# Inverse roots of the row norms on VectorE alone, in the two output stages of a decoder trunk

**Trace summary.** One profiled execution on the slowest core, in us unless ns is written; L12 is line 12 of the kernel. 1 busy time (PEld: TensorE's weight loads), 2 busy tenths in 40 slices (PEclk: granted clock), 3 DMA queues, 4 the chain that ended last, 5 costly groups with the idle time before them and its releaser, 6 DMA issues. The chain is left out here.

```text
span 2864.1 us, 39445 instructions
## 1 busy us (share of the span) xinstructions
PE 2717.9 (95%) x14124; PEld 2351.9 (82%) x14124; DVE 1189.8 (42%) x2209; ACT 973.7 (34%) x2163; POOL 449.0 (16%) x330
## 2 busy tenths in 40 slices
PE   6999999999799799999989999989999987899997
PEld 5999999999777568888858888877888867788884
DVE  7311111111243355555564554554444433455552
ACT  6211111111155434444443443343333333233332
POOL 1010110101012211111111111111111110233331
PEclk9999999999999999999999999999999985999999
DMA  4232323322455431111131111131111116433330
GB/s 155 85 103 70 109 95 106 103 70 95 142 189 174 139 130 49 41 40 41 63 104 43 48 48 41 46 120 51 60 59 59 50 37 210 170 133 133 134 119 31
DMA packets 128411, 264.49 MB, mean 92 GB/s; under 512 B 14125, under 2 KB 81541, under 8 KB 126794
## 3 DMA queue, kind: packets, MB, share of 16 engines
q1 hardware_dynamic: 122138, 219.41, 23.3%
q10 hardware_dynamic: 6192, 44.01, 4.8%
HBM read 198.21 MB, written 109.19 MB: 107 GB/s over the span
## 5 line engine op out<-in xcount | busy, mean ns | idle before, releaser
L1070 PE MATMUL g_proj<-g_w_hi,g_ht_hi 128*128 128x512 f32 (+1 forms) x1224 | 509.2, 416 | 19.7 <-DVE g_w_lo L1385 19.4
L1072 PE MATMUL g_proj<-g_w_hi,g_ht_lo 128*128 128x512 f32 (+1 forms) x1224 | 485.5, 397 | 0.0
L1071 PE MATMUL g_proj<-g_w_lo,g_ht_hi 128*128 128x512 f32 (+1 forms) x1224 | 485.1, 396 | 0.0
L249 PE MATMUL a_pair<-a_ht_hi,a_w_hi 128*128 128x412 f32 (+1 forms) x1280 | 448.9, 351 | 2.0 <-DVE a_ht_lo L409 2.0
L251 PE MATMUL a_pair<-a_ht_hi,a_w_lo 128*128 128x412 f32 (+1 forms) x1280 | 448.1, 350 | 0.0
L250 PE MATMUL a_pair<-a_ht_lo,a_w_hi 128*128 128x412 f32 (+1 forms) x1280 | 448.0, 350 | 0.0
L1070 PEld LDWEIGHTS g_proj<-g_w_hi,g_ht_hi 128*128 128x128 f32 (+1 forms) x1224 | 223.5, 183 | 72.9 <-DVE g_w_lo L1385 14.2
L1072 PEld LDWEIGHTS g_proj<-g_w_hi,g_ht_lo 128*128 128x128 f32 (+1 forms) x1224 | 223.1, 182 | 64.1 <-issue 3.2
L1071 PEld LDWEIGHTS g_proj<-g_w_lo,g_ht_hi 128*128 128x128 f32 (+1 forms) x1224 | 224.1, 183 | 49.5 <-issue 2.4
L249 PEld LDWEIGHTS a_pair<-a_ht_hi,a_w_hi 128*128 128x128 f32 x1280 | 241.6, 189 | 3.0 <-DVE a_ht_lo L409 2.4
L250 PEld LDWEIGHTS a_pair<-a_ht_lo,a_w_hi 128*128 128x128 f32 x1280 | 241.4, 189 | 1.0
(11 more groups left out here) (222 smaller groups left out, 4924.6 us busy)
## 6 DMA issues: line engine op xcount, KB each, us to landing
out_cache_kv_g_sample<-cache_kv_g ACTq DMA_DIRECT2D x72, 410.0 KB, 3.5
scratch_partial<-g_part SPq DMA_DIRECT2D x48, 520.0 KB, 2.9
d_part<-scratch_partial SPq DMA_DIRECT2D x48, 520.0 KB, 4.6
g_tok<-scratch_hn_rows SPq DMA_DIRECT2D x48, 512.0 KB
a_w_raw<-a_w_in SPq DMA_DIRECT2D x32, 512.0 KB, 5.4
a_x<-x_prompt SPq DMA_DIRECT2D x16, 512.0 KB, 3.5
b_y_raw<-scratch_y_t SPq DMA_DIRECT2D x16, 512.0 KB, 4.3
b_x<-x_prompt SPq DMA_DIRECT2D x16, 512.0 KB
```

The costliest lines, as they stand in the source:

```text
L249: nc.tensor.matmul(out, hi, ht_hi[:, k, cols], start=(k == 0), stop=False)
L1070: nc.tensor.matmul(out, hi, w_hi[:, k, cols], start=(k == 0), stop=False)
L1071: nc.tensor.matmul(out, hi, w_lo[:, k, cols], start=False, stop=False)
L1072: last = nc.tensor.matmul(out, lo, w_hi[:, k, cols], start=False, stop=(k == KT - 1))
```

**Timings so far.**

| | before |
|---|---|
| time, median of 3 runs (lowest to highest) | 2865.52 us (2865.38 to 2869.56) |
| span of the profiled execution | 2864.1 us |
| busy: TensorE, VectorE, ScalarE | 95%, 42%, 34% |
| first output stage: start of b_hn of t0, t1, t13, t16 | 812.70, 822.61, 965.45, 995.20 us |
| the same stage: distance between matmul starts while TensorE runs without a wait | about 0.226 us, 48 matmuls a tile |
| the same stage: ACT_TABLE_LOAD ahead of the squares (L646) and of Sqrt (L649) | 7 and 7, 1283 ns each, both in the loop's first tile |
| b_h on GpSimd beside b_y_lo on VectorE, and alone | 3.39 us, 2.39 us |
| b_out waited for b_y_lo | 9.1 us in all, 5 times, longest 2.3 us |
| last stage, t16: start of Sqrt, start of d_normed, start of the last store | 2856.12, 2857.48, 2861.30 us |
| last stage, t15: start of the table load ahead of Sqrt (1.28 us), start of d_normed | 2836.94, 2839.66 us |
| last stage, TensorE's only wait longer than a matmul: for d_normed of t15 | 5.4 us |

**Reference program.**

```python
def rms_norm(x, g):
    x32 = x.astype(jnp.float32)
    y = x32 * lax.rsqrt(jnp.mean(x32 * x32, axis=-1, keepdims=True) + EPS)
    return (y * g.astype(jnp.float32)).astype(x.dtype)

# layer 0, output:  x = x + rms_norm((y * silu(z)) @ w_out, g_post)
# layer 1, output:  x = x + rms_norm(merge_groups(res, z, w_out), g_post)
# and the keys, values and queries of layer 1 read rms_norm(x, ...)
```

**Patch.**

`reciprocal_root` (six VectorE instructions behind ScalarE's Sqrt) is replaced in the two output stages by `inverse_root`: thirteen VectorE instructions on one number a row, nearly all waiting for the one before. ScalarE's two Sqrt a tile in the first stage and one in the last are gone, and with them the tile of eps. The first stage of the kernel keeps `reciprocal_root`.

```diff
+def inverse_root(dve, done, before, square_sum, mean, work, root):
+    nc = dve.bass
+    nc.vector.tensor_scalar(mean, square_sum, 1.0 / D, EPS, ALU.mult, ALU.add).then_inc(done, 1)
+    dve.wait_ge(done, before + 1)
+    nc.vector.tensor_scalar(work.bitcast(I32), mean.bitcast(I32), 1, None, ALU.logical_shift_right).then_inc(done, 1)
+    dve.wait_ge(done, before + 2)
+    nc.vector.tensor_scalar(root.bitcast(I32), work.bitcast(I32), -1.0, MAGIC, ALU.mult, ALU.add).then_inc(done, 1)
+    for step, offset in enumerate((-3.0, -12.0, -768.0)):
+        at = before + 3 + 3 * step
+        dve.wait_ge(done, at)
+        nc.vector.tensor_tensor(work, root, root, ALU.mult).then_inc(done, 1)
+        dve.wait_ge(done, at + 1)
+        nc.vector.tensor_tensor(work, work, mean, ALU.mult).then_inc(done, 1)
+        dve.wait_ge(done, at + 2)
+        nc.vector.scalar_tensor_tensor(out=root, in0=work, scalar=offset, in1=root, op0=ALU.add, op1=ALU.mult)\
+          .then_inc(done, 1)
+    dve.wait_ge(done, before + 12)
+    nc.vector.tensor_scalar(root, root, -1.0 / 8192.0, None, ALU.mult).then_inc(done, 1)
+ROOT_STEPS = 13
...
# first output stage, ScalarE
-                act.wait_ge(s_square, 2 * t + 1)
-                nc.scalar.activation(stat[u][0:n, 1:2], stat[u][0:n, 0:1], ACT.Sqrt, scale=1.0 / D,
-                                     bias=eps[0:n, :]).then_inc(s_root, 1)
...
-                act.wait_ge(s_square, 2 * t + 2)
-                nc.scalar.activation(stat[u][0:n, 4:5], stat[u][0:n, 3:4], ACT.Sqrt, scale=1.0 / D,
-                                     bias=eps[0:n, :]).then_inc(s_root, 1)
-                act.wait_ge(s_rstd, 12 * t + 12)
+                act.wait_ge(s_rstd, ROOT_STEPS * (2 * t + 2))
...
# first output stage, VectorE (the second norm likewise)
-                dve.wait_ge(s_root, 2 * t + 1)
-                reciprocal_root(dve, s_rstd, 12 * t, stat[u][0:n, 0:1], stat[u][0:n, 1:2],
-                                scratch[0:n, :], stat[u][0:n, 2:3])
+                dve.wait_ge(s_square, 2 * t + 1)
+                inverse_root(dve, s_rstd, 2 * ROOT_STEPS * t, stat[u][0:n, 0:1], stat[u][0:n, 1:2],
+                             scratch[0:n, 0:1], stat[u][0:n, 2:3])
...
# last stage, ScalarE
-                act.wait_ge(s_square, t + 1)
-                nc.scalar.activation(stat[0:n, 1:2], stat[0:n, 0:1], ACT.Sqrt, scale=1.0 / D,
-                                     bias=eps[0:n, :]).then_inc(s_root, 1)
...
# last stage, VectorE
-                dve.wait_ge(s_root, t + 1)
-                reciprocal_root(dve, s_rstd, 6 * t, stat[0:n, 0:1], stat[0:n, 1:2], scratch[0:n, :], stat[0:n, 2:3])
+                dve.wait_ge(s_square, t + 1)
+                if above(t, 1):
+                    dve.wait_ge(s_normed, t)
+                inverse_root(dve, s_rstd, ROOT_STEPS * t, stat[0:n, 0:1], stat[0:n, 1:2], scratch[0:n, 0:1], stat[0:n, 2:3])
```

More of the change, by code:

```diff
@@ L52, in reciprocal_root @@
     nc.vector.tensor_tensor(out, r, e, ALU.mult).then_inc(done, 1)
+MAGIC = float(0x5F3759DF)
+I32 = mybir.dt.int32
+def inverse_root(dve, done, before, square_sum, mean, work, root):
[17 more added lines that the diff above has]
+ROOT_STEPS = 13
 def conv_projection_phase(nc, x_prompt, x_sample, state_conv, norm_pre, w_in, w_conv,
@@ L521, in conv_output_phase @@
         gain = sb("b_gain", [P, D])
-        eps = sb("b_eps", [P, 1])
         stat = [sb(f"b_stat{b}", [P, 6]) for b in range(2)]
-        scratch = sb("b_scratch", [P, 3])
+        scratch = sb("b_scratch", [P, 1])
         out_ps = [ctx.enter_context(nc.psum_tensor(f"b_out{b}", [P, D], F32)) for b in range(2)]
@@ L529, in conv_output_phase @@
         s_gain = sem("b_gain_landed")
-        s_eps = sem("b_eps_ready")
         s_wraw = [sem(f"b_w_landed{b}") for b in range(RAW)]
@@ L539, in conv_output_phase @@
         s_square = sem("b_squares")
-        s_root = sem("b_roots")
         s_rstd = sem("b_rstd_steps")
@@ L664, in _ @@
             y_high(0, 0, 0)
-            act.wait_ge(s_eps, 1)
             for k in range(KT):
@@ L686, in norms @@
                 n = NS if isinstance(t, int) and t == NT else P
-                dve.wait_ge(s_root, 2 * t + 1)
-                reciprocal_root(dve, s_rstd, 12 * t, stat[u][0:n, 0:1], stat[u][0:n, 1:2],
-                                scratch[0:n, :], stat[u][0:n, 2:3])
+                dve.wait_ge(s_square, 2 * t + 1)
+                inverse_root(dve, s_rstd, 2 * ROOT_STEPS * t, stat[u][0:n, 0:1], stat[u][0:n, 1:2],
+                             scratch[0:n, 0:1], stat[u][0:n, 2:3])
                 if isinstance(t, int) and t == 0:
                     dve.wait_ge(s_gain, 16)
-                dve.wait_ge(s_rstd, 12 * t + 6)
+                dve.wait_ge(s_rstd, ROOT_STEPS * (2 * t + 1))
                 nc.vector.scalar_tensor_tensor(out=normed[0:n, :], in0=out_ps[u][0:n, :],
@@ L697, in norms @@
                     y_low(t + 2, u)
[L698 to L702, removed]
+                dve.wait_ge(s_square, 2 * t + 2)
+                inverse_root(dve, s_rstd, ROOT_STEPS * (2 * t + 1), stat[u][0:n, 3:4], stat[u][0:n, 4:5],
+                             scratch[0:n, 0:1], stat[u][0:n, 5:6])
             y_low(0, 0)
@@ L1855, in attention_output_phase @@
         small = sb("small", [P, 3, HEADS])
-        eps = sb("eps", [P, 1])
         stat = sb("stat", [P, 3])
-        scratch = sb("scratch", [P, 3])
+        scratch = sb("scratch", [P, 1])
         ident = sb("ident", [P, P])
@@ L1867, in attention_output_phase @@
         s_ident = sem("ident_ready")
-        s_eps = sem("eps_ready")
         s_tok = [sem(f"tok_landed{b}") for b in range(2)]
@@ L1883, in attention_output_phase @@
         s_square = sem("squares")
-        s_root = sem("roots")
         s_rstd = sem("rstd_steps")
@@ L2049, in root @@
                 if above(t, 1):
-                    act.wait_ge(s_rstd, 6 * t)
+                    act.wait_ge(s_rstd, ROOT_STEPS * t)
                 nc.scalar.activation(square[0:n, :], out_ps[0:n, :], ACT.Square,
                                      accum_out=stat[0:n, 0:1]).then_inc(s_square, 1)
-                act.wait_ge(s_square, t + 1)
-                nc.scalar.activation(stat[0:n, 1:2], stat[0:n, 0:1], ACT.Sqrt, scale=1.0 / D,
-                                     bias=eps[0:n, :]).then_inc(s_root, 1)
             def weights(t):
@@ L2102, in normalise @@
                 n = height(t)
-                dve.wait_ge(s_root, t + 1)
-                reciprocal_root(dve, s_rstd, 6 * t, stat[0:n, 0:1], stat[0:n, 1:2], scratch[0:n, :], stat[0:n, 2:3])
+                dve.wait_ge(s_square, t + 1)
+                if above(t, 1):
+                    dve.wait_ge(s_normed, t)
+                inverse_root(dve, s_rstd, ROOT_STEPS * t, stat[0:n, 0:1], stat[0:n, 1:2], scratch[0:n, 0:1], stat[0:n, 2:3])
                 if above(t, 1):
                     dve.wait_ge(s_y, t)
-                dve.wait_ge(s_rstd, 6 * t + 6)
+                dve.wait_ge(s_rstd, ROOT_STEPS * (t + 1))
                 nc.vector.scalar_tensor_tensor(out=normed[0:n, :], in0=out_ps[0:n, :], scalar=stat[0:n, 2:3],
@@ L2162, in step @@
                     low(token_job(t + 2), ht_hi, ht_lo, height(t + 2))
-            nc.vector.memset(eps[:], EPS).then_inc(s_eps, 1)
             low(0, ht_hi, ht_lo, P)
```

**Estimate beforehand.** The prediction took the loop from one b_hn to the next in the first output stage as the bound; +10 (t1 to t13), +7 (t14 to t16), about 2 (t0, t1) and +1.2 us (end) made about +20: 2885.5 us, between 2874 and 2895.

**Outcome.** New time over old: 1.0052, so slower.

The changed kernel takes 2882.62 us (median of 4 runs, 2880.26 to 2885.82), the kernel before, run beside it, 2867.03 us (4 runs, 2865.38 to 2869.56). The ratio is 1.0052 with a 95% interval of 1.0038 to 1.0067: slower, by 15.6 us.

The account below looks back on a forecast made before the run.

Parts of the forecast that it names:

- The bound: First output stage: TensorE, 95% busy, is not the bound; the path from one b_hn to the next is a loop.
- The root's price: Both output stages: thirteen steps and handovers take about 2.55 us against 1.36 before, +1.19 us a root, +2.38 a tile.
- The table loads: First output stage: all fourteen table loads should go, 2.57 us a pair of tiles.
- The step that missed: First output stage, t1 to t13: 12.7 us a tile against 11.9 before, so +10 us.
- GpSimd's 1.0 us delay beside b_y_lo: First output stage: up to 1.0 us more a tile, above 12.36 us where GpSimd's b_h is undisturbed.
- the 24.4 us a pair: First output stage before: a tile with two table loads takes 13.72 us and its neighbour 10.65 us.
- t14 to t16: +7 us: First output stage, last three tiles: no load to lose, so 3 x 2.38 = +7 us.
- t0 and t1 add about 2 us: First output stage, first two tiles: together about 2 us more.
- The last stage: Last output stage: TensorE covers the norm except at t15 (2.72 us becomes about 2.6) and t16, +1.2 us on the end.
- The way to the other side: First output stage: longer roots hide in input waits, removed loads (18 us) outweigh the rest; 2864 us; within 0.2% had chance 0.11.
- The way to more time: High side: a table load may stay at the loop's head, seven times 1.28 us; no separate chance given.

**Why the prediction was right, and where its sum was off.**

The main cause: in the first output stage each of the two roots of a tile lies on a loop that ScalarE's order closes, from one tile's b_hn to the next tile's squares and on to its b_hn. Thirteen dependent VectorE steps in place of Sqrt and five put 1.14 us on each root; taking one Newton step out of both roots gave back 18.5 us of the kernel's time, and adding one cost another 18.5 us, nearly the steps' full length in all 34 roots (0.58 us x 34 = 19.7 us). The kernel is slower by only 15.6 us, because the change gave back time on the same loop. From t1's to t13's b_hn 24 roots of 1.14 us are 27.4 us, and the traces hold against that 16.2 us for the table loads (six tiles, each 2.7 us longer by them than t14's 9.98 us), 3.1 us for the three of these tiles in which b_h was held up by b_y_lo, and 3.9 us for the six tiles between them that waited for their input (10.6 us in the mean): +4.2 us by this sum, +4.0 measured.

The forecast was 2885.5 us, slower, and it came out at 2882.6 us. The difference was forecast at +20 us on a base of 2865.5 us and measured at +15.6 us on 2867.0 us; that the base came out 1.5 us higher brought the forecast time nearer by luck.

The bound. The forecast said that TensorE, 95% busy, is not what bounds this stage. Right: with the table loads alone taken away (Copy for Sqrt) the tiles fell to TensorE's 10.85 us and the kernel to 2856.5 us, 11.0 us under the kernel before, TensorE no longer waited for its input, and ScalarE's squares waited for TensorE, 15.6 us in all. (That run leaves the two Sqrt out, so its norms are no inverse roots; every wait stands as before.)

The root's price. +1.19 us a root was forecast, from a step of 0.19 us and 1.36 us before. The trace has, from the end of the squares' sum, 1.39 us before and 2.53 us after for the second root and 1.40 and 2.54 us for the first: +1.14 us each in the loop, and 1.05 us in the last stage's tile of 8 rows.

The table loads. All fourteen of the stage were forecast to go, 2.57 us a pair of tiles, and they went. In the kernel before, t8's load ahead of Sqrt began at 897.10 us, 0.03 us after the sum's end, and Sqrt at 898.39 us, 1.29 us later:

```profile
896.88 0.19 ACT L646 ACTIVATION_READ_ACCUMULATOR b_square<-b_out 128x1 f32 x1
897.10 1.28 ACT L649 ACT_TABLE_LOAD   x1
898.39 0.29 ACT L649 ACTIVATE b_stat<-b_stat,b_eps 128x1 f32<-128x1 f32 x1
```

On the loop the two loads of a pair cost 2.7 us (12.68 us against 9.98), their 2.57 us and a little overlap lost between neighbours. The Trainium skill (ScalarE: Activation LUTs, What ACT_TABLE_LOAD costs) gives 1283 ns for the load and about 1380 ns more for a drain at each switch. The 1283 ns agree with the rows; the drain does not show in them. An estimate from the page's 2.66 us a switch would be 5.3 us a pair, and the measured 2.7 us decides.

The step that missed: "I take 12.7 for t1 to t13", so "+10 us". It measured 12.24 us a tile and +4.0 us. The term was sized with a share of GpSimd's 1.0 us delay beside b_y_lo left on the path; that share is about 4 us of the 10, and the rest of the miss is mostly the root, 1.14 us for 1.19. The 3.39 us for b_h beside b_y_lo, from which the delay was read, hold only where b_y_lo started first: in the kernel before t6, t8 and t12, by 0.02 to 0.09 us, and these are the tiles of 13.7 us. In t2, t4 and t10 b_h started first and kept its 2.4 us, and these are the tiles of 12.7 us. So the 24.4 us a pair, read from one pair, was a high one; the six pairs average 23.8 us. In the trace after, b_y_lo starts 1.5 us after b_h (945.34 and 943.84 us), so b_h keeps its 2.39 us, and b_y_lo is drawn out instead, to 1.98 us; it ends at 947.32 us, 0.1 us before the sum of the squares that the next root needs anyway. The collision moved to where it costs nothing. GpSimd's row:

```profile
943.84 2.39 POOL L742 TENSOR_TENSOR b_h<-b_x,b_normed 128x1024 f32<-128x1024 f32 x1 [9.88 <-DVE b_normed L712]
```

The loop is thus, within 0.1 us, the 9.98 us of tile t14 before plus 1.14 us for each of two roots.

The tiles without table loads. "t14 to t16: +7 us" measured +6.6 us. "t0 and t1 add about 2 us" measured 0.9 + 2.3 = 3.2 us; t0 lost one exposed load and paid two roots, t1 had no load to lose and paid both.

The last stage. It was forecast at +1.2 us on the end and about nothing elsewhere. With the change in that stage alone the kernel took 2869.0 us against 2867.5 us, an interval from -1.7 to +3.7 us, and its last root 2.46 us where it had been 1.40. TensorE covers the norm of all tiles but t15, the only one for whose d_normed it waited (5.4 us before, 5.3 us after). There table load, Sqrt and five steps took 2.7 us, and the thirteen steps take 2.6 us.

The way to the other side that was named, table loads of 18 us outweighing longer roots that hide in waits, failed on both counts. Without the loads the kernel gained only 11 us before TensorE bounds, and the wait for the input could hide only 0.6 us a pair of tiles (0.67 us in the tile of 10.65 us) against two roots' 2.3 us a tile. Its 2864 us did not add up either: a level stage and +1.2 us on the end are 2866.7 us on the forecast's base. The way to more time, a load left at the loop's head, did not come: the stage has no load after the change.

**What to carry to other kernels.**

Before moving a small function from one engine to another, count dependent steps, not busy time: thirteen instructions on one number a row are 2 us of busy VectorE and 2.5 us of path, twice a tile, though VectorE is busy only 57% of this stage (119 of 211 us) and ScalarE 34%. Look for loops closed by an engine's program order (here tile t+1's squares after tile t's b_hn), since on them every handover is paid in every tile, and such a loop can be the bound though ScalarE, which closes it, is busy half of the stage (98 of 195 us before) and TensorE 91%. A table load has to be priced by its place: of the fourteen in the first output stage all but the first lay on the loop, and the kernel without them was 11 us faster, while of the sixteen ahead of Sqrt in the last stage only t15's was not covered by TensorE.

**What was not expected of the hardware.**

When b_h on GpSimd and b_y_lo on VectorE overlap, the one that started second pays nearly all. The timelines of VectorE and of GpSimd in the kernel before, t12, have b_y_lo ahead by 0.02 us:

```profile
948.67 1.23 DVE L681 TENSOR_TENSOR b_y_lo<-b_y_raw,b_y_hi 128x1024 fp32r<-128x1024 f32 x1
```

```profile
948.69 3.46 POOL L724 TENSOR_TENSOR b_h<-b_x,b_normed 128x1024 f32<-128x1024 f32 x1 [10.97 <-DVE b_normed L693]
```

b_y_lo took its usual 1.23 us and b_h 3.46 in place of 2.39; it ended 2.25 us after b_y_lo. In t4 of the same kernel b_h was ahead by 0.03 us: it took its 2.40 us, and b_y_lo 3.45 us. So a start some hundredths of a microsecond earlier decides whether the tile's path grows by 1.0 us. With one Newton step more, b_h was first:

```profile
941.88 2.65 DVE L701 TENSOR_TENSOR b_y_lo<-b_y_raw,b_y_hi 128x1024 fp32r<-128x1024 f32 x1 [0.88 <-ACT b_y_hi L667]
```

```profile
941.08 2.37 POOL L743 TENSOR_TENSOR b_h<-b_x,b_normed 128x1024 f32<-128x1024 f32 x1 [10.95 <-DVE b_normed L713]
```

Now b_h kept 2.37 us, and b_y_lo ended 1.08 us after it (944.53 against 943.45). The same 1.09 us stand between the ends after the change (947.32 and 946.23), and 1.08 to 1.10 us in its other tiles from t1 to t13, though b_y_lo starts from 1.36 to 2.21 us behind b_h: the second one does nearly all its work once the first is done. The Trainium skill (SBUF — State Buffer, SBUF: two separate sides) states this as a lock on ports that VectorE, with two operands in SBUF, and a GpSimd instruction that reads SBUF share, held for the whole instruction by whichever starts first. The traces here agree, but for about 0.15 us: of b_h's 2.39 us 2.25 come after the first one's end, of b_y_lo's 1.23 us 1.08.
